# Second half of the split input and of the LRU projection weights: four closed pieces, and another order of products

## The edit

The second half of `x` (blocks 4 to 7, one piece of 1 MB) becomes two pieces of 512 KB, and load 3 (units 2 and 3, 1 MB) two pieces of 512 KB, each an array of its own in DRAM; they are issued in turn, input then weights. Unit 1's halves are made in two steps of 512 columns. The copies of units 2 and 3 and of blocks 4 to 7 follow the order of arrival. TensorE takes unit 1's products block by block in the order high-high, high-low, and then its low-weight products; unit 2's high-weight products (16) are taken before the low halves of units 2 and 3 are waited for, and the loop over banks then holds 8 products in place of 12. The number of products, the bytes loaded and the loads' order after the sixth remain. VectorE's `scaled(2)` and `scaled(3)` move ahead of `conv(0)` and `conv(1)`. The arrays' names in the arguments, and in the code that lays them out on the host, follow and are left out here.

```diff
--- before.py
+++ after.py
@@ -107,8 +107,9 @@
 N_LOADS = len(LOADS)
 UNIT_END = [max([u for u, x in enumerate(UNITS) if x[0] <= l] + [-1]) + 1 for l in range(N_LOADS)]
 X_LOADS = [l for l, (name, _) in enumerate(LOADS) if name == "x"]
-X_PIECES = ((0, 1), (1, 1), (2, 2), (4, 4))
-W_PIECES = ((0, 512), (512, 512), (1024, 1024))
+X_PIECES = ((0, 1), (1, 1), (2, 2), (4, 2), (6, 2))
+
+W_PIECES = ((0, 0, 512), (0, 512, 512), (0, 1024, 1024), (3, 0, 1024), (3, 1024, 1024))
 X_PIECE_OF = [p for p, (_, n) in enumerate(X_PIECES) for _ in range(n)]
@@ -233,8 +234,7 @@
         raw_in = [sem(f"raw_in{i}") for i in range(RAW_SLOTS)]
         x_in = [sem(f"x_in{i}") for i in range(len(X_PIECES))]
-        first_in = [sem(f"first_in{i}") for i in range(2)]
-        last_in = [sem(f"last_in{i}") for i in range(2)]
+        w_in = [sem("w_in0"), sem("w_in1"), raw_in[SLOT[0]], sem("w_in3"), raw_in[SLOT[3]]]
         first_half, first_ready = sem("first_half"), sem("first_ready")
         prm_in, cst_in, g_in, small_in, gf_in, x_own_ready, stored = (
             sem("prm_in"), sem("cst_in"), sem("g_in"), sem("small_in"), sem("gf_in"), sem("x_own_ready"), sem("stored"))
@@ -400,7 +400,7 @@
                     for i in range(2):
                         cols = slice(1024 * i, 1024 * i + 1024)
-                        sync.dma_start(raw_slot(l)[:, cols], wts[l, :, cols]).then_inc(last_in[i], 16)
+                        sync.dma_start(raw_slot(l)[:, cols], wts[l, :, cols]).then_inc(w_in[i], 16)
                     return
                 n = LOADS[l][1]
                 src = w_kv if l == NATIVE_OF["KV"][0] else wts[l, :, 0:n]
@@ -410,15 +410,13 @@
                 k, n = X_PIECES[i]
                 l = X_LOADS[k // 4]
                 sync.dma_start(raw_slot(l)[:, 512 * (k % 4):512 * (k % 4 + n)].rearrange("p (k n) -> p k n", k=n),
-                               (xp0, xp1, xp2, xp3)[i]).then_inc(x_in[i], 16)
+                               (xp0, xp1, xp2, xp3, xp4)[i]).then_inc(x_in[i], 16)
             sync.dma_start(prm[:, :], prm_d).then_inc(prm_in, 16)
-            for i in range(3):
+            for i in range(5):
                 load_x(i)
-                at, n = W_PIECES[i]
-                sync.dma_start(raw_slot(0)[:, at:at + n], (wp0, wp1, wp2)[i]).then_inc((*first_in, raw_in[0])[i], 16)
-            load_x(3)
-            load(3)
+                l, at, n = W_PIECES[i]
+                sync.dma_start(raw_slot(l)[:, at:at + n], (wp0, wp1, wp2, wp3, wp4)[i]).then_inc(w_in[i], 16)
             sync.dma_start(cst[:, :], cst_d).then_inc(cst_in, 16)
             load(4)
             sync.dma_start(gw[:, :, :, :, :], w_gate).then_inc(g_in, 16)
@@ -459,7 +457,7 @@
                                         channel_multiplier=1).then_inc(eye_step, 1)
             pool.wait_ge(prm_in, 16)
             for i in range(2):
-                for p in ((0, 1, 2), (3,))[i]:
+                for p in ((0, 1, 2), (3, 4))[i]:
                     pool.wait_ge(x_in[p], 16)
                 own_x = raw_slot(X_LOADS[i]).rearrange("p (k n) -> p k n", k=4)[:, :, FIRST_OWN:SEQ]
                 nc.gpsimd.tensor_tensor(x_g1[:, 4 * i:4 * i + 4, :], own_x,
@@ -527,17 +525,10 @@
         def _(act):
             own_rstd = stat(RDUP + NT - 1)
-            def hi(*units):
-                for u in units:
-                    unit_free(act, u)
-                    nc.scalar.activation(w_part(u, 0), unit_raw(u), ACT.Copy).then_inc(w_half, 1)
-
-            def hi_next(n):
-                n = max(n, 0)
-                hi(*range(state[0], state[0] + n))
-                state[0] += n
-
-            state = [0]
+            def w_high(u, at, n, piece, done):
+
+                act.wait_ge(w_in[piece], 16)
+                nc.scalar.activation(w_part(u, 0)[:, at:at + n], unit_raw(u)[:, at:at + n], ACT.Copy).then_inc(done, 1)
             def x_hi(k):
                 act.wait_ge(x_in[X_PIECE_OF[k]], 16)
@@ -549,21 +540,21 @@
             act.wait_ge(prm_in, 16)
             for i in range(2):
                 x_hi(i)
-                act.wait_ge(first_in[i], 16)
-                cols = slice(512 * i, 512 * i + 512)
-                nc.scalar.activation(w_part(0, 0)[:, cols], unit_raw(0)[:, cols], ACT.Copy).then_inc(
-                    (first_half, w_half)[i], 1)
-            state[0] = 1
+                w_high(0, 512 * i, 512, i, (first_half, w_half)[i])
             x_hi(2)
             x_hi(3)
-            hi_next(1)
-            for k in range(4, KD):
-                x_hi(k)
-            hi_next(2)
+            for i in range(2):
+                w_high(1, 512 * i, 512, 2, (first_half, w_half)[i])
+            x_hi(4)
+            x_hi(5)
+            w_high(2, 0, 1024, 3, w_half)
+            x_hi(6)
+            x_hi(7)
+            w_high(3, 0, 1024, 4, w_half)
             act.wait_ge(sp_step, 1)
             nc.scalar.activation(spw[:, 1, :], spw[:, 0, :], ACT.Exp).then_inc(sp_exp, 1)
             for i in range(4):
-                act.wait_ge(x_in[(1, 2, 3, 3)[i]], 16)
+                act.wait_ge(x_in[i + 1], 16)
                 nc.scalar.activation(sq[:, 2 * i:2 * i + 2, :].rearrange("p k n -> p (k n)"),
                                      raw_slot(X_LOADS[i // 2])[:, 1024 * (i % 2):1024 * (i % 2) + 1024],
                                      ACT.Square).then_inc(sq_ready, 1)
@@ -744,19 +735,27 @@
             dve.wait_ge(hb_ready, 2)
             link(nc.vector.tensor_tensor(spw[:, 0, :], lam, nlam, ALU.min))
+            def w_low(u, i):
+
+                dve.wait_ge((first_half, w_half)[i], u + 1)
+                cols = slice(512 * i, 512 * i + 512)
+                nc.vector.tensor_tensor(w_part(u, 1)[:, cols], unit_raw(u)[:, cols], w_part(u, 0)[:, cols].bitcast(F32),
+                                        ALU.subtract).then_inc((first_ready, w_ready)[i], 1)
+
             for i in range(2):
                 x_split(i)
-                dve.wait_ge((first_half, w_half)[i], 1)
-                cols = slice(512 * i, 512 * i + 512)
-                nc.vector.tensor_tensor(w_part(0, 1)[:, cols], unit_raw(0)[:, cols], w_part(0, 0)[:, cols].bitcast(F32),
-                                        ALU.subtract).then_inc((first_ready, w_ready)[i], 1)
-            state[0] = 1
+                w_low(0, i)
             x_split(2)
             x_split(3)
+            w_low(1, 0)
+            w_low(1, 1)
+            state[0] = 2
+            x_split(4)
+            x_split(5)
             lo_next(1)
-            for k in range(4, KD):
-                x_split(k)
-            lo_next(2)
+            x_split(6)
+            x_split(7)
+            lo_next(1)
             for step, (i, k) in enumerate(((0, 2), (4, 6), (0, 4))):
                 dve.wait_ge(sq_ready, (2, 4, 4)[step])
                 if step == 2:
@@ -814,10 +813,10 @@
             scaled(0)
             scaled(1)
+            scaled(2)
             conv(0)
-            scaled(2)
+            scaled(3)
             conv(1)
-            scaled(3)
             conv(2)
             conv(3)
@@ -1016,33 +1015,41 @@
             pe.wait_ge(const_ready, 1)
             for _ in range(WARM):
                 mm(ps[:, B_SS, 0:P], ones[:, :], ones[:, :], start=True, stop=True)
+            for u in range(2):
+                for i in range(2):
+                    pe.wait_ge(x_high, 2 * u + i + 1)
+                    pe.wait_ge((first_half, w_half)[i], u + 1)
+                    for n in range(NB):
+                        lru_in_by(lx[u], i, n, 0, 0, start=not u and not i)
+                    pe.wait_ge(x_ready, 2 * u + i + 1)
+                    for n in range(NB):
+                        lru_in_by(lx[u], i, n, 0, 1)
+                    if not u:
+                        pe.wait_ge((first_ready, w_ready)[i], u + 1)
+                        for n in range(NB):
+                            ins = lru_in_by(lx[u], i, n, 1, 0)
+                if u:
+                    for i in range(2):
+                        pe.wait_ge((first_ready, w_ready)[i], u + 1)
+                        for n in range(NB):
+                            ins = lru_in_by(lx[u], i, n, 1, 0)
+                used(ins, lx[u])
+            pe.wait_ge(w_half, 3)
+            pe.wait_ge(x_ready, 6)
             for i in range(2):
-                pe.wait_ge(x_high, i + 1)
-                pe.wait_ge((first_half, w_half)[i], 1)
-                for n in range(NB):
-                    lru_in_by(lx[0], i, n, 0, 0, start=not i)
-                pe.wait_ge(x_ready, i + 1)
-                for n in range(NB):
-                    lru_in_by(lx[0], i, n, 0, 1)
-                pe.wait_ge((first_ready, w_ready)[i], 1)
-                for n in range(NB):
-                    ins = lru_in_by(lx[0], i, n, 1, 0)
-            used(ins, lx[0])
-            ready(lx[1])
-            for i in range(2):
-                pe.wait_ge(x_ready, 3 + i)
-                for n in range(NB):
-                    ins = lru_in(lx[1], i, n)
```

(23 more changed lines are left out.)

## What the kernel has to compute

```python
def reference(x, ...):                       # x: (1, 512, 1024) float32
    h = rmsnorm(x, norm1_g[l])
    proj = h @ w_in[l]                       # 1024 -> 256 + 128 + 32 + 512 + 512 + 2048
    q_a, kv_a, k_rope_raw, lru_x, lru_y, gate_logits = split(proj)
    attn = mla_mixer(q_a, kv_a, k_rope_raw, ...) @ w_o_attn[l]
    rec = rglru_bidir(lru_x, conv_w[l], conv_b[l], w_r, b_r, w_i, b_i, lam)
    rec = (jax.nn.gelu(lru_y) * rec) @ w_o_lru[l]
    gates = jax.nn.sigmoid(gate_logits)
    x = x + (g_attn * attn + g_rec * rec) @ w_out[l]
    h2 = rmsnorm(x, norm2_g[l])
    x = x + (jax.nn.silu(h2 @ w_ffn_gate[l]) * (h2 @ w_ffn_up[l])) @ w_ffn_down[l]
    return rmsnorm(x, final_g)
```

## The kernel as it stood

| what | value |
|---|---|
| time, median of 3 (range) | 203.76 us (203.39 to 205.01) |
| the profiled execution's own time | 203.68 us |
| its span on core 0, the slowest (all cores) | 201.9 us (197.7 to 201.9 us) |
| PE busy | 190.2 us, 94% of the span |
| PE clock granted, mean on core 0 | 0.883 |
| DVE, ACT, POOL busy | 77.9, 77.6, 27.0 us |
| DMA, hardware queue | 62.44 MB, 93.2% of 16 engines' span |
| wait of PE at L1009 for `w_lo` (L722) | 3.8 us in 2 waits |

### Its profile

One profiled execution on the slowest core, in us unless ns is written; L12 is line 12 of the kernel. 1 busy time (PEld: TensorE's weight loads), 2 busy tenths in 40 slices (PEclk: granted clock), 3 DMA queues, 4 the chain that ended last, 5 costly groups with the idle time before them and its releaser, 6 DMA issues.

```text
span 201.9 us, 2412 instructions; the slowest of 8 cores (197.7 to 201.9 us)
## 1 busy us (share of the span) xinstructions
PE 190.2 (94%) x928; PEld 100.1 (50%) x928; DVE 77.9 (39%) x154; ACT 77.6 (38%) x134; POOL 27.0 (13%) x64
## 2 busy tenths in 40 slices
PE   8969699999999989998999999899999999999991
PEld 8948488995376343232963332233233334773320
DVE  1466757796120899459993120200101010011102
ACT  4347981327994997598512010103001000120001
POOL 6022002274701215001120000010000000000000
PEclk9999889988888988898889888998889888998889
DMA  4999999999999999999999999999999999999701
GB/s 90 288 306 312 338 333 337 341 331 341 336 344 341 328 360 333 346 346 331 338 323 339 346 329 336 342 315 296 351 357 323 354 336 339 346 338 322 228 11 52
DMA packets 9820, 62.60 MB, mean 310 GB/s; under 512 B 1232, under 2 KB 1360, under 8 KB 2768
## 3 DMA queue, kind: packets, MB, share of 16 engines
q1 hardware_dynamic: 9808, 62.44, 93.2%
HBM read 62.18 MB, written 0.26 MB: 309 GB/s over the span
## 4 chain that ended last, share of the span: by engine, by line
PE 74%; ACT 9%; DMA 7%; DVE 5%; SPq 2%; issue 1%; POOL 0%; DVEq 0%; ACTq 0%
PE ps L1244 21%; PE ps L1099 16%; PE ps L1263 11%; DMA raw<-in_wts 7%; PE ps L1009 6%; PE ps L1075 6%; PE ps L1085 5%; ACT lru L604 2%; PE ps L1196 2%; ACT lru L598 1%; PE ps L1215 1%; ACT L604 1%; PE ps L1111 1%; DVE w_lo L722 1%; SPq L412 1%
## 5 line engine op out<-in xcount | busy, mean ns | idle before, releaser
L1244 PE MATMUL ps<-late,mix 128*64 128x512 f32 (+2 forms) x144 | 22.0, 459 | 0.2 <-DVE mix L953 0.2
L1009 PE MATMUL ps<-x_hl,w_hi 128*128 128x512 f32 x64 | 20.2, 413 | 0.0
L1075 PE MATMUL ps<-xc,gw 128*128 128x512 f32 x32 | 17.4, 687 | 0.0
L705 ACT ACTIVATE s_buf<-ps,st 128x512 f32<-128x512 f32 (+1 forms) x3 | 2.0, 651 | 37.4 <-PE ps L1244 37.4
L1009 PE MATMUL ps<-x_hl,w_lo 128*128 128x512 f32 x32 | 12.4, 418 | 3.8 <-DVE w_lo L722 3.8
L1244 PEld LDWEIGHTS ps<-late,mix 128*64 128x64 f32 x144 | 9.9, 145 | 10.9 <-issue 9.4
L1009 PEld LDWEIGHTS ps<-x_hl,w_hi 128*128 128x128 f32 x64 | 12.7, 199 | 2.7
L1099 PE MATMUL ps<-late,xg 128*64 128x512 f32 x48 | 13.0, 685 | 0.0
L598 ACT ACTIVATE lru<-lru,dec 128x512 f32<-128x512 f32 x16 | 12.2, 818 | 0.0
L594 ACT ACTIVATE lru<-ps,hb 128x512 f32<-128x512 f32 x16 | 10.4, 691 | 2.7 <-PE ps L1075 2.7
L1099 PE MATMUL ps<-raw,xg 128*64 128x128 f32 (+2 forms) x80 | 10.8, 430 | 0.0
(11 more groups left out here) (204 smaller groups left out, 276.5 us busy)
## 6 DMA issues: line engine op xcount, KB each, us to landing
late<-in_wts SPq DMA_DIRECT2D x22, 1024.0 KB, 23.6
raw<-in_wts SPq DMA_DIRECT2D x18, 1024.0 KB, 20.8
lru<-in_wts SPq DMA_DIRECT2D x6, 1024.0 KB, 20.6
gw<-in_wts SPq DMA_DIRECT2D x2, 1024.0 KB, 24.0
xc<-in_wts SPq DMA_DIRECT2D x2, 1024.0 KB, 23.6
xs<-in_wts SPq DMA_DIRECT2D x2, 1024.0 KB, 25.6
small<-in_w_small SPq DMA_DIRECT2D x1, 1280.0 KB, 24.4
raw<-in_xp SPq DMA_DIRECT2D x1, 1024.0 KB, 11.6
```

The costliest lines, as they stand in the source:

```text
L1009: return mm(ps[:, n, :], unit(u, 2)[w][:, i, P * n:P * n + P], x_hl[:, k, x, :], start=start, stop=stop)
L1075: mm(ps[:, gate_bank(pair, part), :], gw[:, d, part, n, :], xc[:, n, :], start=True, stop=True).then_inc(gate_done, 1)
L1244: ins = mm(ps[OWN * side:OWN * side + OWN, bank, at:at + width], h2T[:, j // 2, j % 2, :], raw_slot(l)[:, col:col + width], start=not j, s ...
```

## Forecast, written ahead of the run

The prediction took arrival as the bound at the start, then a TensorE that hardly stops with DMA near its full share. 203.8 less about 1.8 us gave 202.0, with a little for earlier landing 201.8 us; range 200.2 to 203.5.

## Timing with the edit

Change in run time: -1.1%.

The changed kernel took 201.99 us (median of 6 runs, 201.25 to 202.13), the kernel before 203.63 us beside it (6 runs, 203.35 to 205.14): ratio 0.9891, 95% interval 0.9857 to 0.9924. The profiled execution took 202.13 us.

What follows compares the result with a forecast made beforehand.

Steps and rivals of the forecast that it cites:

- TensorE starts unit 1 at 13.05 us and unit 2's 16 high-weight products at 18.5 us, with no second wait: First stage: unit 1 starts near 13.05 instead of 14.76 us, 1.7 us gained; unit 2's 16 products fill to about 22.3 us.
- 3.4 us reach the latents: First stage to latents: about 3.8 us off, less 0.4 us because the squares start at most 1 us earlier.
- The order carries the gain: First stage: with last low halves there at about 22.3 us, 32 products are left instead of 48; about 3.8 us off.
- The last load's landing at 194.4 us holds the end at 195.4 us: End: last half lands near 194.4 us, its four products take 1.0 us; end moves about 1.8 us, from 197.17 to 195.4.
- the 0.7 us read there: Near the end, core 2 before the change: TensorE was said to wait already 0.7 us for the last load's halves.
- the prediction's way to no gain: Whole kernel: smaller pieces cost transfer time, last loads land 2 us later, giving 204.5 us; slower by over 1% had 0.07.
- 201.8 us: Whole kernel's forecast time, range 200.2 to 203.5; chances: faster by over 1% 0.45, within 1% 0.48, slower 0.07.

## Review

### Why the time fell by 1.6 us, and what of the prediction held

The main cause, as the runs have it: in the first stage TensorE waits less for halves of the weights. Waits up to 45 us fell from 2.82 to 1.19 us in the mean of the eight cores, and the last product ends 1.0 us sooner in the mean and 1.6 us sooner on the slowest core of either trace (197.1 to 195.6 us); the time fell from 203.63 to 201.99 us. In time the pieces are the stronger part. Alone (the input's second half and load 3 in 512 KB pieces, copies in the order of arrival, TensorE's order as before) they gave 0.990 and 0.992 of the time before, on two chips, the order of products alone 0.996, and the whole change 0.989, 0.9935 and 0.993 on three.

In the first stage the two parts are about equal. On cores that are never at 0.81 before the latents, these start at 36.6 us before the change (four cores), 34.2 us with the pieces alone (four), 34.1 us with the order alone (two) and 33.4 us with both (16). All four cores of before, and four of the 16, also have a stretch of 3.4 us at half clock in there, which goes with their waits. What the order brings there was lost again to the clock on the chip where pieces and whole change ran side by side. In the executions traced the cores that set the time have one stretch of some 160 us at 0.81, which costs 30 us in either kernel. With the pieces alone it began near 19 us, in part before the latents, and with the whole change near 36 us, all of it behind them; the latents started at 35.5 to 36.8 us and at 32.9 to 33.2 us, the last product ended at 199.5 to 200.6 us and at 199.9 to 200.4 us. On the chip of the first comparison, which gave the 1.6 us, neither part ran alone, so how the gain divides there is not known.

**TensorE starts unit 1 at 13.05 us and unit 2's 16 high-weight products at 18.5 us, with no second wait.** Held: 12.88 and 19.16 us on the same core, and both waits, 1.91 and 1.92 us, fell to 0.38 us together. But the 16 products did not end near 22.3 us, together with the last low halves: at 0.27 us each they ended near 23.4 us, and the low halves were there at 21.1 us. On core 7 unit 1's weights landed late and brought 1.97 us of waiting back, and it was the slowest core.

**3.4 us reach the latents.** Mis-sized. It was 2.8 us on that core and 1.6 us in the mean of cores (36.4 to 34.8 us). The term, 16 products at 0.24 us less 0.4 us, was worked out on the core that waited most, 3.83 us, where the mean was 2.8 us; and it priced the products at full clock, while the granted clock from 7 to 36 us went from 0.94 to 0.88 on that core. Between cores at full clock in later traces, on other chips, the same change brings 36.6 to 33.4 us, 3.2 us, near the forecast; so it was the price at full clock that the forecast had. That a core which waits for arrivals hides what a lower clock costs, and pays it once the waits are gone, is argued from the traces; no run isolates it.

**The order carries the gain.** This was the prediction's reason: 48 products were left at 22.4 us and would be 32. It is half of the mechanism, for it took the last low halves as fixed at 22.3 us. It left out that closed pieces shorten the copies behind the last landing from one high and two low ones, 1.07 + 2.36 us, to one of each, 1.07 + 1.23 us. ScalarE's and VectorE's copies on core 0 of the kernel before:

```profile
18.83 2.01 ACT L533 ACTIVATE w_hi<-raw 128x1024 fp32r<-128x1024 f32 x2 [0.65 <-DMA raw<-in_wts]
19.92 2.36 DVE L722 TENSOR_TENSOR w_lo<-raw,w_hi 128x1024 fp32r<-128x1024 f32 x2 [0.75 <-ACT w_hi L533]
```

So the pieces alone cut the second wait from 1.9 to 0.7 us, core 0 against core 0, on different chips. With the pieces there, the 16 early products have little left to fill, and they bring TensorE to the sums of squares 0.4 to 1.4 us before these are there, on cores at full clock.

**The last load's landing at 194.4 us holds the end at 195.4 us.** The limit is real, but it did not act where the prediction put it. The last load comes in two halves, and before the change the second was issued at 165.7 us on core 0. After it, it was issued at 160.7 us and landed at 191.9 us, not 194.4 us, and that core gained 3.1 us with no wait for DMA; one core's landing had been taken for fixed. Nor was there a wait of TensorE's on core 2 before the change: the 0.7 us read there are idle time between two weight loads, 0.36 us each, as it also stands before weight loads that wait for nothing, and the products ran on without a gap. The mean of cores stayed (192.7 and 192.4 us), and four cores of the other die now wait 0.58 to 2.70 us for loads, where one had waited 1.14 us. That takes 0.6 us of the 1.6 us that the cores gain at the latents in the mean. The transfers were not slowed by the smaller pieces, which was the prediction's way to no gain: the last landing came no later. Cores that ran at full clock nearly all through spanned 196.4 to 197.3 us in the kernel before with its two waits filled by unread products, with 10 to 13 us of such waits (195.6 to 199.6 us over all executions with the full bytes), and 190.4 to 193.4 us in the changed kernel when 2 MB less was loaded: this is the floor, and the transfers set it. On a chip where the slowest cores lost 30 us to the clock, taking those 2 MB away changed the time by 0.2 us, within its uncertainty.

**201.8 us.** Measured 201.99 us. That the sum came so near is in part luck: a first stage that was rated too high was set against a cap that acted on other cores than the one it was worked out for. A third share was not in it: the time lost to the clock rose by 0.7 us in the mean, 2.3 us on core 0 (23.0 to 25.3 us). Whether the change caused that rise, or it is the spread between two executions, no run here settles.

### What to carry to other kernels

When a load is converted after it lands, count the copies that stand behind the last landing; splitting the load so that only one unit's copies stand there cuts the wait, though the bytes come no sooner. Before filling a wait with real work by a new order, see what the engine reaches next, as the wait may only move. Compare stages only between cores at the same granted clock. And price a removed wait from all cores, not from the slowest one, and next to the landing of the last load: a stage that ends 3 us sooner is worth only what transfers and clock leave of it.

### What the runs showed of the hardware that was not expected

Fourteen products that nobody reads, placed in two waits of TensorE, made the kernel before 1.9% faster on one chip (0.9811, 0.9773 to 0.9849). On another chip the same kernel took 207.0 us (204.48 to 207.53) against 208.64 us. What differs in the traces is when the stretch at a granted clock of 0.81 begins: near 19 us into the span on six of eight cores of the kernel before (traced on another chip with the same times), near 74 us on all eight with them. A core whose stretch begins near 19 or 36 us has a mean clock near 0.85, one whose stretch begins near 74 us 0.88. The mean clocks of all runs say the same as the traces: in the kernel before, 82 of 120 core readings on the one chip and 70 of 96 on the other were below 0.86; with the waits filled, 0 of 48 and 8 of 48. A late start is no property of these products alone, as two cores of the kernel before and two with the pieces alone had it too. The mechanism is not shown; the runs show the order of events only. On the chip of the first comparison the clock fell to 0.81 in many stretches, mostly of some 15 to 30 us, and no kernel with filled waits ran there. The Trainium skill, "TensorE: Matmul & The Clock Gate", section "Seeing it yourself", tells of a current limiter that takes a whole die to 13/16 of the clock once a third core of it runs dense matmuls. The level agrees with the 0.81 of these traces. The extent does not: with the whole change beside the other two kernels, cores 0 and 1 spent 160.8 us at that level, while cores 2 and 3 of the same die never fell to it.

```profile
core 0: 205.2 us, clock 0.846
core 1: 205.0 us, clock 0.850
core 2: 198.0 us, clock 1.000
core 3: 197.4 us, clock 0.995
```

Every wait of 1.97 us or more that TensorE had between 7 and 45 us, in any of these traces, came with 3.4 us at a clock of 0.50, the level of 1.2 GHz, that began between 0.4 us ahead of the wait's end and 1.7 us after it: seven of seven. Of the shorter ones some came with one (1.71 and 1.92 us) and some not (1.91 and 1.82 us). Near the end of the span it is no rule: of seven waits for loads of 1.97 us or more, four came with one and three, of 2.04, 2.10 and 2.15 us, with none. Where the stretch comes, the wait costs twice, itself and up to 1.7 us of work. The same page, section "What's actually happening", says that activity is what releases the clock from its lower level; the seven stretches beside seven waits agree with it, the three late waits without one show that a wait of this length does not always bring the lower level back.
